# Final norm and stores by token halves in a two-layer trunk, a second tile scaled by GpSimd, and one named table set for Ln and Exp

## What was changed

The Ln and Exp table set is loaded by name at the start, after each output gate and after the last gates of a layer. Ln and Exp of a norm's half follow each other, and each half's sum waits for that half's squares alone. The last scaling goes half by half, six tiles on VectorE and two on GpSimd, and stores are of two tiles by one half.

```diff
@@ -58,7 +58,7 @@
 PANELS_MLP = 2 * KT * CHUNKS
 PANELS_LAYER = PANELS_MIX + KT + PANELS_MLP + 4 + KT
 PANELS = 2 * PANELS_LAYER
-FINAL_GP = 1
+FINAL_GP = 2
 
 GROUPS = [1 if i < 4 else 2 for i in range(NQT)]
 GROUPS_HEAD = sum(GROUPS)
@@ -389,12 +389,14 @@
                 with sp.Fori(1, KT // 2) as i:
                     wo_and_residual(Idx(0, [(2, i)]), False)
                 load_panels(st["mlp"], PANELS_MLP + 4 + KT)
-            for o in range(KT):
-                if o < KT - FINAL_GP:
-                    sp.wait_ge(final_ready, o + 1)
-                else:
-                    sp.wait_ge(final_gp, o - (KT - FINAL_GP) + 1)
-                sp.dma_start(out_t[o], h[:, o]).then_inc(out_stored, 16)
+            for half in range(2):
+                for o in range(0, KT, 2):
+                    if o < KT - FINAL_GP:
+                        sp.wait_ge(final_ready, (KT - FINAL_GP) * half + o + 2)
+                    else:
+                        sp.wait_ge(final_gp, FINAL_GP * half + o - (KT - FINAL_GP) + 2)
+                    sp.dma_start(out_t[o:o + 2, :, half_cols(half)].rearrange("a p n -> p a n"),
+                                 h[:, o:o + 2, half_cols(half)]).then_inc(out_stored, 16)
             sp.wait_ge(out_stored, 16 * KT)
 
 
@@ -408,8 +410,8 @@
 
             def norm_sums(n):
 
-                pe.wait_ge(sq_added, 16 * (n + 1))
                 for half in range(2):
+                    pe.wait_ge(sq_added, 16 * n + 15 + half)
                     nc.tensor.matmul(s_ps[:, 0, half_cols(half)], ones[:], sumsq[:, half], start=True,
                                      stop=True).then_inc(norm_sum, 1)
 
@@ -818,11 +820,13 @@
 
                 all_squares(st["norm"] + 3, spill if layer == 0 else None)
 
-            gp.wait_ge(norm_root, 2 * 7)
-            for o in range(KT - FINAL_GP, KT):
-                steps.link(nc.gpsimd.tensor_tensor(h[:, o], h[:, o], rstd[:], ALU.mult))
-                nc.gpsimd.tensor_scalar(h[:, o], h[:, o], gcol[:, 6 * KT + o:6 * KT + o + 1], None,
-                                        ALU.mult).then_inc(final_gp, 1)
+            for half in range(2):
+                gp.wait_ge(norm_root, 2 * 6 + half + 1)
+                for o in range(KT - FINAL_GP, KT):
+                    out = h[:, o, half_cols(half)]
+                    steps.link(nc.gpsimd.tensor_tensor(out, out, rstd[:, half_cols(half)], ALU.mult))
+                    nc.gpsimd.tensor_scalar(out, out, gcol[:, 6 * KT + o:6 * KT + o + 1], None,
+                                            ALU.mult).then_inc(final_gp, 1)
 
 
         @block.scalar
@@ -850,15 +854,16 @@
                     A(next_hi[:, o.cols(1), half_cols(half)].rearrange("p a n -> p (a n)"), src, ACT.Copy,
                       scale=gcol[:, o.cols(1, add=KT * n)]).then_inc(x_hi_ready, 1)
 
+            def ln_exp_tables():
+                nc.scalar.preload_act_table_set("natural_log_exp_and_others")
+
             def norm_root_of(n):
 
                 for half in range(2):
                     act.wait_ge(norm_sum, 2 * n + half + 1)
                     r = rstd[:, half_cols(half)]
                     A(r, s_ps[:, 0, half_cols(half)], ACT.Ln, scale=1.0 / D, bias=eps).then_inc(norm_ms, 1)
-                for half in range(2):
                     act.wait_ge(norm_ms, 2 * n + half + 1)
-                    r = rstd[:, half_cols(half)]
                     A(r, r, ACT.Exp, scale=-0.5).then_inc(norm_root, 1)
 
             def taker(share, first, work):
@@ -980,6 +985,7 @@
                 for half in halves:
                     act.wait_ge(unit_free, p.times(2).at(half + 1))
                     A(zs[:, half], zt[:, half], ACT.Sigmoid).then_inc(sig_ready, 1)
+                ln_exp_tables()
 
             def gla_head(hd, share, first, following):
                 def unit_work(p, u):
@@ -1694,10 +1702,12 @@
             gla_head(Idx(3), GLA_SHARE[6], p + 20, False)
             last_gates(p + 23)
             rest_of_layer(1)
-            norm_scale(6)
-            for o in range(KT - FINAL_GP):
-                V.scalar_tensor_tensor(h[:, o], h[:, o], gcol[:, 6 * KT + o:6 * KT + o + 1], rstd[:], ALU.mult,
-                                       ALU.mult).then_inc(final_ready, 1)
+            for half in range(2):
+                dve.wait_ge(norm_root, 2 * 6 + half + 1)
+                for o in range(KT - FINAL_GP):
+                    out = h[:, o, half_cols(half)]
+                    V.scalar_tensor_tensor(out, out, gcol[:, 6 * KT + o:6 * KT + o + 1], rstd[:, half_cols(half)],
+                                           ALU.mult, ALU.mult).then_inc(final_ready, 1)
 
 
 def kernel(**inputs):
```

## What the kernel has to compute

```python
def rmsnorm(x, g):
    y = xf * lax.rsqrt(jnp.mean(xf * xf, axis=-1, keepdims=True) + EPS)
    return (y * g).astype(x.dtype)

for i in range(DEPTH):
    hn = rmsnorm(h, norm_mix[i])
    h = h + (even_mixer(hn, ...) if i % 2 == 0 else odd_mixer(hn, ...))
    h = h + mlp_sq_relu(rmsnorm(h, norm_mlp[i]), w_up[i], w_down[i])
    gate = jax.nn.sigmoid(rmsnorm(h, norm_ple[i]) @ w_ple_gate[i])
    h = h + gate * (p[i] @ w_ple_proj[i])
return rmsnorm(h, norm_final)
# forgetting attention: log_f = log_sigmoid(...); GLA: gk = log_sigmoid(...) / 16,
# exp of its cumulated sums, an RMSNorm per head, then o * silu(g)
```

## The kernel as it stood

| | |
|---|---|
| median of three runs | 2783.31 us (2783.09 to 2785.25) |
| profiled execution | 2783.12 us, span 2781.5 us |
| PE busy | 2684.2 us (97%) |
| DVE busy | 1287.9 us (46%) |
| ACT busy | 913.9 us (33%) |
| POOL busy | 179.5 us (6%) |
| mean granted TensorE clock | 0.99 of full speed |

### Its profile

How to read it: one execution, slowest core, us unless ns; L and a number is a source line. 1 busy time by engine, 2 the same in 40 slices (tenths; PEclk the granted TensorE clock), 3 DMA queues, 4 the chain that set the end, 5 groups by cost and what they waited for, 6 DMA issues and landing times.

```text
span 2781.5 us, 33585 instructions
## 1 busy us (share of the span) xinstructions
PE 2684.2 (97%) x12564; PEld 2218.7 (80%) x12564; DVE 1287.9 (46%) x1739; ACT 913.9 (33%) x1310; POOL 179.5 (6%) x177
## 2 busy tenths in 40 slices
PE   7899999699999999999999999999999999999996
PEld 5777888588888888888778888878888888888875
DVE  6766655543223232234554657664323323233454
ACT  5555544433112121123442333443312212123332
POOL 5000000020000000002120000002000000000212
PEclk9999999999999999999999999999999999999998
DMA  3100000021111111111231011022111111111121
GB/s 117 31 31 23 26 28 24 22 100 53 46 45 53 45 50 48 45 53 45 91 104 40 24 31 38 23 69 76 50 49 45 53 45 47 51 45 53 45 76 68
DMA packets 38300, 139.67 MB, mean 50 GB/s; under 512 B 4368, under 2 KB 4384, under 8 KB 38224
## 3 DMA queue, kind: packets, MB, share of 16 engines
q1 hardware_dynamic: 35424, 128.99, 14.7%
q0 software_dynamic: 2224, 7.54, 0.7%
q10 hardware_dynamic: 576, 2.10, 0.2%
HBM read 129.70 MB, written 8.91 MB: 50 GB/s over the span
## 4 chain that ended last, share of the span: by engine, by line
PE 84%; DVE 6%; ACT 5%; issue 2%; DMA 1%; POOL 1%; DVEq 0%; SPq 0%; ACTq 0%; POOLq 0%
PE gemm_ps L405 25%; PE gemm_ps L407 25%; PE gemm_ps L406 25%; PE to_ps L507 1%; PE s_ps L591 1%; ACT prob L913 1%; PE s_ps L405 1%; DVE wlo L1170 1%; PE s_ps L407 1%; PE s_ps L406 1%; POOL sumsq L767 1%; DMA wraw<-panels 1%; ACT whi L840 1%; PE s_ps L618 0%; PE to_ps L406 0%
## 5 line engine op out<-in xcount | busy, mean ns | idle before, releaser
L405 PE MATMUL gemm_ps<-a_hi,whi 128*128 128x512 f32 x2048 | 824.7, 403 | 24.8 <-DVE a_lo L1179 15.1
L407 PE MATMUL gemm_ps<-a_hi,wlo 128*128 128x512 f32 x2048 | 801.4, 391 | 0.0
L406 PE MATMUL gemm_ps<-a_lo,whi 128*128 128x512 f32 x2048 | 800.5, 391 | 0.0
L405 PE MATMUL gemm_ps<-b_hi,whi 128*128 128x512 f32 x1280 | 499.6, 390 | 0.0
L407 PE MATMUL gemm_ps<-b_hi,wlo 128*128 128x512 f32 x1280 | 498.0, 389 | 0.0
L406 PE MATMUL gemm_ps<-b_lo,whi 128*128 128x512 f32 x1280 | 497.9, 389 | 0.0
L405 PEld LDWEIGHTS gemm_ps<-a_hi,whi 128*128 128x128 f32 x2048 | 387.3, 189 | 107.2 <-issue 23.9
L407 PEld LDWEIGHTS gemm_ps<-a_hi,wlo 128*128 128x128 f32 x2048 | 385.9, 188 | 83.0
L406 PEld LDWEIGHTS gemm_ps<-a_lo,whi 128*128 128x128 f32 x2048 | 387.2, 189 | 72.2 <-issue 1.4
L840 ACT ACTIVATE whi<-wraw 128x1024 fp32r<-128x1024 f32 x218 | 229.5, 1053 | 575.2 <-PE gemm_ps L407 543.6
L1170 DVE TENSOR_TENSOR wlo<-wraw,whi 128x1024 fp32r<-128x1024 f32 x218 | 268.3, 1231 | 85.2 <-ACT whi L840 71.1
(11 more groups left out here) (235 smaller groups left out, 2401.3 us busy)
## 6 DMA issues: line engine op xcount, KB each, us to landing
wraw<-panels SPq DMA_DIRECT2D x218, 512.0 KB, 3.6
h<-x_t SPq DMA_DIRECT2D x12, 512.0 KB, 5.5
h_spill<-h POOLq DMA_DIRECT2D x8, 512.0 KB, 3.0
h<-h_spill SPq DMA_DIRECT2D x8, 512.0 KB, 5.1
out_t<-h SPq DMA_DIRECT2D x8, 512.0 KB, 2.9
h<-x_t ACTq DMA_DIRECT2D x4, 512.0 KB, 10.8
p_raw<-p_t POOLq DMA_DIRECT2D x2, 1024.0 KB, 5.6
level_masks<-lmask_built POOLq DMA_DIRECT2D x1, 512.0 KB, 2.9
```

The costliest lines, as they stand in the source:

```text
L405: nc.tensor.matmul(out, hi_w, hi_x, start=start, stop=False, skip_group_check=True)
L406: nc.tensor.matmul(out, hi_w, lo_x, start=False, stop=False, skip_group_check=True)
L407: return nc.tensor.matmul(out, lo_w, hi_x, start=False, stop=stop, skip_group_check=True)
```

## Forecast, written ahead of the run

TensorE, busy 97% of the span, was taken as the bound; ScalarE counts only where TensorE or the end waits. Terms 7.7 + 1.3 + 2 - 2 = 9 us less gave 2774 us, range 2768 to 2780.

## Measured

Run time stayed within half a per cent, down by 0.37%.

The changed kernel took 2773.87 us, median of six runs (2772.03 to 2774.41), where the kernel before took 2783.64 us (2783.09 to 2785.25). The ratio is 0.9963, with a 95% interval of 0.995 to 0.9976: 9.8 us less. The profiled executions differ by 10.5 us of span, 2781.5 against 2771.0.

A forecast was written before the change was run, and what follows sets the result against it.

The forecast's parts named there:

- Serial loads at the front, in the last attention head and at the start of the linear attention: First norm and log-sigmoid, last attention head's norm, linear attention's start: six table loads fall away, about 7.7 us gained.
- Inner norms hide their loads: The other norms: their loads are hidden under a unit of matmuls, so nothing was counted.
- First level of the first linear-attention head: Head 0 of the linear attention, first level: 1.3 us more gain expected.
- The last output gate pays: Last output gate, by halves ahead of the output projection: one more sigmoid load and restore, some 1.3 to 2.6 us lost.
- The tail: After the last product: second root about 3.5 us earlier, 1.5 us given back in scaling, so 2 us gained.
- The way to a loss: Restores behind all eight gates delay weight copies (8 x 1.28), GpSimd finishes last: about 2787 us; slower had 0.04.
- GpSimd's second tile is a loss: Last scaling: a second GpSimd tile doubles the 6.2 us stretch that slows VectorE to about 12; 1.5 us given back.

The follow-up runs named there:

- the halves alone: The changed kernel without the named loads and with both Ln of a norm ahead of both Exp: 2782.78 us, ratio 0.9996 to the kernel before.

## Afterwards

### Why the prediction came out near the measured time

The main cause of the gain is the set that holds both Ln and Exp: it took away table loads that stood in serial stretches. With the named loads alone put into the kernel before, it took 2776.23 us against 2783.9, 7.7 us of the 9.8 that the whole change gives. The halved tail alone took 2782.78 us, which can't be told from no change. What the halves add to the set is read from the traces: from the last sigmoid to the end the kernel before took 27.6 us, with the set alone 26.2, with both 23.9. The times of the set alone and of both have intervals that overlap. Loads fell from 51 to 23, at 1.28 us each 36 us of ScalarE, and only where TensorE or the end waited for ScalarE did that become time.

- **Serial loads at the front, in the last attention head and at the start of the linear attention.** Six loads, 7.7 us, were forecast. The traces show 3.9, 3.2 and 1.3 us, 8.4 in all. Of the 3.2 the loads account for 2.7, what the last head gives with the named set alone; the other 0.5 us also stands in the trace of the halved tail without the set, which keeps both loads. So the loads gave 7.9 us, and this term came out as forecast. The Trainium skill, "ScalarE: Activation LUTs", section "Table sets: the hidden batching unit", says that Ln followed by Exp needs one load from the set that has both; the trace agrees, with 23 loads for 51. The same page gives about 2.66 us for a switch of sets; here an Exp starts 1.30 us after the start of its load (2761.14 to 2762.44 in the trace of the halved tail without the named set), and the measurement decides.
- **Inner norms hide their loads.** This step of the prediction failed in part: it counted nothing for the norms of the MLPs and of the gates, and each of the two gate norms gave 0.9 us. With two loads put back in all four inner norms the kernel took 2774.39 us, not the 10.2 us more of eight serial loads; the MLP norms lost nothing, each gate norm 1.0 us.
- **First level of the first linear-attention head.** Mis-sized: 1.3 us forecast, about 0.4 net over the heads. The norm of the last linear-attention head, for which nothing was counted, gave another 0.7.
- **The last output gate pays.** It restores the set behind each half; some 1.3 to 2.6 us of loss were forecast, 2.1 came. But the sigmoid load and restore between its halves are only 0.7 us of it; without them 1.4 us remain, with the restore behind the second half still ahead of TensorE's operands.
- **The tail.** The second half's root came 3.5 us sooner, as forecast, but the term was mis-sized, 2 us against 3.7. Scaling starts with the first root, 5.8 us sooner relative to the last sigmoid, and the forecast had used the second. Against it stand 2.4 us more of scaling, where 1.5 had been given back (11.50 us before, 13.89 after). The halves do this only with the shared set: without it the first Exp waits for the second Ln and a load, and the stretch from the last sigmoid to the end takes 27.5 us, as good as the 27.6 of before, against 23.9 with it. That kernel also made both Ln ahead of both Exp; half by half without the set was not run.
- **The way to a loss did not come.** It had the restores behind all eight output gates delay the weight copies by 10.2 us and GpSimd finish last. Over the linear-attention heads the changed kernel is 0.4 us faster; only the last gate cost time, the 2.1 us above. GpSimd ends at 2766.11 us, 0.3 us ahead of VectorE. The 2787 us given for this way is 2.5 us more than its terms make, 2774.3 and 10.2 us; what GpSimd would add had no working.
- **GpSimd's second tile is a loss.** The forecast direction is right: with one tile on GpSimd VectorE needs 12.34 us for 14 operations, with two 13.89 us for 12, and the end comes 1.3 us sooner. GpSimd's own stretch grew from 6.2 us to 13.5, where about 12 were forecast. One operation of VectorE varies, by the view of that line (shortest, median, longest, in ns). In the changed kernel:

```profile
L1709 DVE SCALAR_TENSOR_TENSOR h<-h,gcol,rstd x12: 736/1173/1853, 2752.6 to 2765.7; 128x512 f32<-128x512 f32 x12
```

And with one tile on GpSimd:

```profile
L1708 DVE SCALAR_TENSOR_TENSOR h<-h,gcol,rstd x14: 734/736/1853, 2752.8 to 2764.4; 128x512 f32<-128x512 f32 x14
```

The Trainium skill, "SBUF — State Buffer", section "SBUF: two separate sides", says that a VectorE operation with two SBUF inputs and a GpSimd operation that reads SBUF exclude each other for a whole instruction. The trace agrees in kind: 0.74 us at best, 1.85 us for the longest.

So the forecast of 2774 us and the measured 2773.87 agree closer than the terms do, and that closeness is in part luck. The tail, the gate norms, the norm of the last linear-attention head and the stretches of the serial loads gave some 5 us more than forecast (1.7, 1.8, 0.7 and 0.7). Against them stands a loss of 1.9 us between the last attention head and the first MLP, in which no load lies, and some 0.9 us less at the first linear-attention head. In that stretch the kernel before shows a granted TensorE clock of 1.00. The row is of the view by windows: window, us, then busy us and instructions of PE, PEld, DVE, ACT and POOL, then the granted clock, DMA share and GB/s.

```profile
535.00:560.00 25.00, 16.46 (x96) 13.31 (x95) 10.03 (x16) 7.92 (x14) 0.91 (x2) 1.00 0.32 114
```

The changed kernel has 0.86, and TensorE is busy longer for fewer matmuls:

```profile
535.00:560.00 25.00, 19.54 (x86) 15.43 (x87) 9.96 (x15) 7.02 (x11) 2.52 (x3) 0.86 0.43 148
```

The whole loss falls on some ten matmuls. Their window in the kernel before:

```profile
555.70:558.00 2.30, 2.30 (x10) 1.92 (x11) 0.55 (x1) 1.25 (x2) 0.61 (x1) 1.00 1.06 353
```

And in the changed kernel:

```profile
548.50:552.90 4.40, 4.40 (x11) 3.43 (x12) 1.35 (x2) 2.63 (x5) 1.22 (x2) 0.50 0.99 373
```

The granted clock there is 1.00 in one and 0.50, the lower level of 1.2 GHz, in the other. The halved tail without the named set, whose loads there are those of the kernel before, has 0.86 between 535 and 560 us as well, and loses 2.3 us against the kernel before in the same stretch:

```profile
535.00:560.00 25.00, 16.92 (x81) 12.99 (x81) 9.98 (x17) 8.69 (x15) 1.22 (x2) 0.86 0.34 126
```

So the dip does not need the named set. The traces of the other four kernels have it too, with 0.80 to 0.93 between 535 and 560 us; only the one trace of the kernel before has 1.00. That kernel's clock varies from one execution to the next: of 18, seven with a mean granted clock of 0.990 took 2781.46 to 2783.40 us, and eleven with 0.987 to 0.989 took 2783.80 to 2785.90. The traced one, 2783.12 us, has 0.990. How often the kernel before keeps 1.00 in this stretch stays open, so the 1.9 us can't be put down to the change.

### What to carry to other kernels

A table load is worth its 1.28 us only where the chain of waits runs through ScalarE; count the loads on that chain, and look at every place where a restored set now stands ahead of an operand. Splitting a tail by halves pays when the first half's whole chain can finish before the second half's data is there, and a table load shared by both halves undoes it. Give GpSimd a part of an elementwise step only if the time that it adds to VectorE's operations is less than the operations that it saves.

### What the runs showed that was not expected

- TensorE ran at a granted clock of 0.86 between 535 and 560 us in the changed kernel and in the halves alone, where the trace of before had 1.00, and the changed kernel lost 1.9 us between the last attention head and the first MLP. With the named set alone it was 0.51 just ahead of the linear attention, and that trace shows no gain there.
- A load left out between the two halves of a gate gave 0.7 us of an expected 1.9, since the sigmoid behind it then waited 0.63 us for VectorE.
- One load still stands on the chain of the tail. In the changed kernel TensorE summed half 0 from 2746.19 us, but its Ln started at 2751.17, behind the last square and the named load of 1.28 us. ScalarE had been idle for 1.49 us just ahead of that square. Whether the end would come sooner with the load moved there was not tried.
